# ScalarE's Silu between the two halves of the next expert's high parts

## The chip, the cores and the metric

The kernel runs on one core of one Trainium2 chip. The metric is the time on the device in microseconds, the median of several executions. Engines: TensorE (PE, and PEld for its weight loads), VectorE (DVE), ScalarE (ACT), GpSimd (POOL), and SyncE (SP), which only issues transfers here.

## The reference, cut to what matters

One layer of a streaming encoder over 2080 tokens (2048 and 32) of width 1024. The first part, a mixer of gated convolution and linear recurrence, is not touched. The second is a mixture of 16 experts, each token routed to two of them:

```python
h = jax.nn.silu(jnp.einsum('nd,edf->nef', xt, moe_w1)) * jnp.einsum('nd,edf->nef', xt, moe_w3)
h = h * gates.astype(h.dtype)[..., None]
y = jnp.einsum('nef,efd->nd', h, moe_w2)
...
x = layer_norm(ALPHA * x + hier_moe(x, ...), ln2_g, ln2_b)
```

Each expert's `w1` and `w3` are 1024 x 256, its `w2` is 256 x 1024, all in float32.

## The kernel before

The expert stage, `moe_phase`, goes through the routed tokens in tiles of 128 rows, sorted by expert. One tile is one step; there are 41 here. The float32 products are made of three products of shorter numbers: each operand is split into a high part (a Copy into the short type, on ScalarE) and a low part (the difference, on VectorE), and high x high, high x low and low x high are added up in PSUM.

The weights of an expert come as float32 into one raw buffer for `w1` and `w3` together (`w13_raw`, two halves of 1 MB) and one for `w2`. `hi13` (line 1110) makes the two high halves on ScalarE, `lo13` (line 1116) the low halves on VectorE, `hi2` and `lo2` (lines 1122 and 1126) the same for `w2`. The high and low parts have two buffers, so that an expert is split while the one before it is used: in the first step of each expert (the flag `split`, read from a plan on the chip) the next one's weights are split. That is 15 times, in the steps whose first half starts at 795, 816, 851, 869, 887, 915, 938, 969, 989, 1009, 1031, 1052, 1083, 1113 and 1143 us. The trace names tiles by the memory they lie in: `x_hi<-x_hi_p` on line 1114 is a half of the high part of `w13`, `w_lo<-x_hi_p,x_hi` on line 1119 is a low half, `w_hi<-x_hi_p` on line 1124 and `w_lo<-x_hi_p,w_hi` on line 1128 are the parts of `w2`, and `x_hi_p<-ps_h` on line 1555 is the Silu.

The engines run their steps from queues in program order and meet at semaphores. In step s:

- TensorE: the output product of tile s-1 (line 1439, needs `ht_lo`), the transposes of tile s's hidden rows (line 1476, need `hid`), the turn of tile s+2 (line 1426, needs its rows loaded), the first product of tile s+1 (line 1459, needs the split weights).
- ScalarE: high part of the hidden rows of s-1 (line 1516), high part of tile s+1 (line 1522), its residual copy (line 1529), both halves of `hi13` if split, Silu of tile s (line 1555), the root of a finished tile (line 1534) with a small Silu behind it that brings the table back (line 1560), `hi2` if split.
- VectorE: the low part of the hidden rows (line 1587), the low part of tile s+1 (line 1591), normalising and summing of finished tiles (lines 1668, 1672, 1653, 1656, 1661), the first low half if split, `hid` of tile s (line 1597: Silu x gate x second product), the second low half if split, the addition of output and residual of s-1 (line 1607), `lo2` if split.
- SyncE: the rows of tile s+3 (line 1294), the store of the result of s-1 (line 1307, behind VectorE's addition), a gate load (line 1303), and the raw weights of the expert after the next (line 1272), each part when its low part has been made.

Finished tiles begin to be normalised in the steps from about 966 us on. The steps are partly unrolled and partly in loops (`steps`, line 1211).

Of the kernel before, what the change touches and what calls it, by code (L numbers as in the profile page):

```python
# [1069 lines left out]
class ExpertWeights:  # L1070
# [36 lines left out]
    def raw_half(self, i):  # L1107
        return self.w13_raw[:, i * (KT // 2):(i + 1) * (KT // 2)]

    def hi13(self, act, n, at):  # L1110

        for i in range(2):
            act.wait_ge(self.s_r13[i], n * 16 + 16)
            act.activation(self.half(self.w13_hi, at, i), self.raw_half(i), ACT.Copy).then_inc(self.s_13hi, 1)  # L1114

# [17 lines left out]
def moe_phase(nc, rt, ew, squares, xs_scr, g_scr, o_scr, fin_scr, y_out, w13, w2, ln, consts_in, wreg, x_raw):  # L1133

    with ExitStack() as ctx:
# [75 lines left out]
        def steps(eng, emit, ready=None):  # L1211

            emit(0, 0, 0, 3, None)
            eng.wait_ge(s_plan, 1)
            for s in range(1, 7):
                emit(s, s % 2, s // 2, 3, None)
            eng.wait_ge(s_pairs, 1)
            pairs = eng.value_load(planned[0:1, 0:1], min_val=0, max_val=PLAN // 2 - FTAIL - 3) + (FTAIL + 3)  # L1220
            with eng.Fori(3, PLAN // 2 - FTAIL) as h:
                with eng.If(h < pairs - FTAIL):
                    emit(h * 2 + 1, 1, h, 3, None)
                    emit(h * 2 + 2, 0, h + 1, 3, None)
            if ready:
                ready()

            def pair(tile, h, more):
                emit(h * 2 + 1, 1, h, 3, (None, None, tile(-1)) if more else None)
                emit(h * 2 + 2, 0, h + 1, 3, (tile(1), tile(0), None))  # L1230

            h = pairs - FTAIL
            emit(h * 2 + 1, 1, h, 3, None)
            emit(h * 2 + 2, 0, h + 1, 3, (last_tile(0), None, None))
            for f in range(2):
                pair(lambda n: last_tile(f + n), pairs - (FTAIL - 1 - f), f)
            with eng.Fori(0, (FPAIR - 2) // 2) as i:
                for at in range(2):
                    pair(lambda n: (i * 2 + (2 + at + n), (at + n) % 2, (at + n) % 2, i + (2 + at + n) // 2),
                         i * 2 + (pairs - (FTAIL - 3 - at)), True)  # L1240
            for n in range(2 * FLAST):
                f = FPAIR + n
                emit(pairs * 2 - (2 * FLAST - 1 - n), (n + 1) % 2, pairs - (FLAST - (n + 1) // 2), min(3, 2 * FLAST - 1 - n),
                     (last_tile(f + 1), last_tile(f), last_tile(f - 1)))
            return pairs * 2, pairs

        def last_tile(f):

            at = f - FPAIR
            b = f % 2 if at <= 0 else (2, 1, 0, 2, 3, 4)[at - 1]  # L1250
            used = {2: at // 4, 3: 0, 4: 0}.get(b, f // 2 if at <= 0 else FPAIR // 2 + 1 - b)
            return f, b, f % 2 if f < NT - 2 else f - NT + 4, used
# [4 lines left out]
        def early(s, n):  # L1257
            return isinstance(s, int) and s < n

        def slot(par, h):  # L1260

            return bass.ds(((h + 1) % 2) * 2 + (1 - par), 1)

        def flat(ap):
            return ap.rearrange("p o n -> p (o n)")
# [246 lines left out]
        @block.scalar  # L1512
        def _(act):
            def h_hi(s):
                act.wait_ge(s_th, s + 1)
                act.activation(ht_hi[:], ps_ht[:, 0:FT], ACT.Copy).then_inc(s_hhi, 1)

            def x_hi(s, par):
                act.wait_ge(s_tx, s + 1)
                if not early(s, 2):  # L1520
                    act.wait_ge(s_h, s - 1)
                act.activation(xt_hi[:, par], ps_x[:], ACT.Copy).then_inc(s_xhi, 1)

            def residual(s, par, h):

                act.wait_ge(s_xg[par], h * 16 + 16)
                if not early(s, XS):
                    act.wait_ge(s_ev, s - (XS - 1))
                act.activation(flat(xr[:, slot(par, h)]), xg[:, par], ACT.Copy, scale=ALPHA / 2).then_inc(s_xr, 1)

            def root(tile):
                f, b = tile[0], tile[2] % 2
                act.wait_ge(s_mv, f + 1)
                act.activation(std[:, b:b + 1], mv[:, b, 1:2], ACT.Sqrt, bias=eps[:]).then_inc(s_std, 1)

            def step(s, par, h, left, tiles):
                if early(s, 1):
                    act.wait_ge(s_h, 1)
                    act.activation(sil[:], ps_h[0][:, 0:FE], ACT.Silu).then_inc(s_sil, 1)
                    x_hi(1, 1)  # L1540
                    residual(1, 1, 0)
                    act.wait_ge(s_sil, 1)
                    return
                expert = act.value_load(plan[0:1, 0, bass.ds(s, 1)], min_val=0, max_val=NE - 1)
                split = act.value_load(plan[0:1, 2, bass.ds(s, 1)], min_val=0, max_val=1)
                at = bass.ds((expert + 1) % 2, 1)
                h_hi(s - 1)
                if left:
                    x_hi(s + 1, 1 - par)
                    residual(s + 1, 1 - par, h + par)  # L1550
                with act.If(split):
                    ew.hi13(act, expert + 1, at)
                act.wait_ge(s_h, s + 1)
                act.wait_ge(s_hid, s)
                act.activation(sil[:], ps_h[par][:, 0:FE], ACT.Silu).then_inc(s_sil, 1)
                if tiles and tiles[1]:
                    root(tiles[1])
                    if left:

                        act.activation(idle[:], eps[:], ACT.Silu)  # L1560
                with act.If(split):
                    act.wait_ge(s_o, s)
                    ew.hi2(act, expert + 1, at)
                act.wait_ge(s_sil, 1)
                act.wait_ge(s_sil, s + 1)

            ew.hi13(act, 0, first)
            rt.gate_exp(act, LAST)

            act.wait_ge(rt.s_exp, LAST + 1)  # L1570
            act.activation(idle[:], rt.gex[:, 0, 0:1], ACT.Silu)
            x_hi(0, 0)
            ew.hi2(act, 0, first)
            residual(0, 0, 0)
            last, _ = steps(act, step)
            h_hi(last)
            for f in range(NT - 3, NT):
                root(last_tile(f))
# [337 lines left out]
```

## Time and profile before

| | |
|---|---|
| median of 3 runs | 1240.68 us (1239.52 to 1245.97) |
| the profiled execution | 1238.49 us, its span 1236.8 us |
| granted TensorE clock, mean | 0.972 |
| PE busy | 1131.2 us, 91% |
| DVE busy | 810.0 us, 65% |
| ACT busy | 539.0 us, 44% |
| POOL busy | 187.0 us, 15% |
| DMA | 221.07 MB, 179 GB/s in the mean |

The shares are means over stages with different limits, and a busy PE is not a PE at its peak. The expert stage runs from about 790 us to the end. In a timeline a row gives the start, the duration, the engine, the line and the operation, what it writes and reads, and in brackets the engine's idle time before it with what ended it.

### The profile page before, as it was taken

Reading aid. Unit: us, or ns where it says so; the run is one execution under the profiler, and the core shown is the slowest. Engines: PE = TensorE matmul, PEld = TensorE weight load, DVE = VectorE, ACT = ScalarE, POOL = GpSimd, SP = SyncE. Lnnn points to the kernel's source line nnn. Section 1 sums busy time; section 2 is a strip of 40 time slices with the busy share of each in tenths; the row PEclk is TensorE's granted clock in tenths of the full one; section 3 lists DMA queues with packets and bytes.
Section 4 is the critical chain, followed back from the end, with each engine's and each line's share of the span. In section 5 each row is a group of like instructions: output and inputs, shape, how many; then the busy total and the mean of one; then the engine's idle time right before and its main releaser. Section 6 shows DMA issues by size and latency. Waiting matters only on the chain. (4 is left out here: it accounts for less than half of the span.)

```text
span 1236.8 us, 20763 instructions
## 1 busy us (share of the span) xinstructions
PE 1131.2 (91%) x5734; PEld 999.6 (81%) x5735; DVE 810.0 (65%) x1530; ACT 539.0 (44%) x703; POOL 187.0 (15%) x189
## 2 busy tenths in 40 slices
PE   6999999999999999989999985799998999999980
PEld 6999999999889999878888864578887777777760
DVE  4666453374436457567777766875765788788885
ACT  4465343353336345412332223444644575656530
POOL 1000000010001001102222313406001022122222
PEclk9999999999999999989999988899999999999995
DMA  5332599757983633634444228665756788877654
GB/s 190 115 104 65 124 149 97 88 124 116 98 88 127 272 156 92 198 105 160 138 136 156 95 79 266 216 239 179 300 220 248 273 302 325 347 300 266 234 185 177
DMA packets 86988, 221.07 MB, mean 179 GB/s; under 512 B 18992, under 2 KB 45648, under 8 KB 80656
## 3 DMA queue, kind: packets, MB, share of 16 engines
q1 hardware_dynamic: 57824, 129.90, 32.1%
q0 software_dynamic: 18160, 59.53, 14.4%
q10 hardware_dynamic: 10944, 30.95, 14.0%
q8 instruction: 26, 0.43, 0.2%
q14 instruction: 34, 0.28, 0.1%
HBM read 133.75 MB, written 86.58 MB: 178 GB/s over the span
## 5 line engine op out<-in xcount | busy, mean ns | idle before, releaser
L1459 PE MATMUL ps_h<-x_hi,xt_hi 128*128 x320 | 128.7, 402 | 2.3 <-issue 1.4
L1459 PE MATMUL ps_h<-x_hi,xt_lo 128*128 x320 | 125.1, 391 | 0.0
L1459 PE MATMUL ps_h<-w_lo,xt_hi 128*128 x320 | 124.8, 390 | 0.0
L287 PE MATMUL ps_vb_c<-x_hi,w_hi 128*128 (+1 forms) x320 | 115.2, 360 | 9.8 <-DVE x_lo L461 9.8
L287 PE MATMUL ps_vb_c<-x_hi,w_lo 128*128 (+1 forms) x320 | 114.4, 358 | 0.0
L287 PE MATMUL ps_vb_c<-x_lo,w_hi 128*128 (+1 forms) x320 | 113.8, 356 | 0.0
L287 PE MATMUL ps_va_b<-x_hi,w_lo 128*128 (+1 forms) x320 | 112.7, 352 | 0.0
L287 PE MATMUL ps_va_b<-x_hi,w_hi 128*128 (+1 forms) x320 | 112.6, 352 | 0.0
L287 PE MATMUL ps_va_b<-x_lo,w_hi 128*128 (+1 forms) x320 | 111.8, 349 | 0.0
L1119 DVE TENSOR_TENSOR w_lo<-x_hi_p,x_hi 128x2048 f32 (+1 forms) x32 | 73.1, 2288 | 6.4 <-ACT x_hi L1114 4.7
L1459 PEld LDWEIGHTS ps_h<-x_hi,xt_hi 128*128 128x128 f32 x320 | 60.1, 188 | 18.3 <-issue 6.9
L476 DVE SCALAR_TENSOR_TENSOR xc<-vb,par,xc 128x416 f32<-128x416 f32 (+1 forms) x60 | 39.1, 652 | 52.3 <-ACT xc L348 48.5
L287 PEld LDWEIGHTS ps_vb_c<-x_hi,w_hi 128*128 128x128 f32 x320 | 61.4, 192 | 11.4 <-issue 8.6
L1459 PEld LDWEIGHTS ps_h<-x_hi,xt_lo 128*128 128x128 f32 x320 | 60.0, 188 | 12.8
L1607 DVE TENSOR_TENSOR w_lo_p<-ps_o,w_hi_p 128x512 f32<-128x512 f32 x82 | 52.7, 685 | 26.9 <-PE ps_o L1439 26.8
L1459 PEld LDWEIGHTS ps_h<-w_lo,xt_hi 128*128 128x128 f32 x320 | 60.1, 188 | 11.6
L995 ACT ACTIVATE x_lo<-ps_r_i 128x1024 fp32r<-128x1024 f32 x17 | 17.5, 1028 | 115.1 <-PE ps_r_i L922 115.1
L1114 ACT ACTIVATE x_hi<-x_hi_p 128x2048 f32 (+1 forms) x32 | 59.7, 1907 | 7.8 <-PEq L801 4.2
L287 PEld LDWEIGHTS ps_vb_c<-x_hi,w_lo 128*128 128x128 f32 x320 | 61.5, 192 | 1.0
L287 PEld LDWEIGHTS ps_vb_c<-x_lo,w_hi 128*128 128x128 f32 x320 | 61.4, 192 | 0.8
L1439 PE MATMUL ps_o<-w_hi,ht_hi 128*128 x164 | 52.8, 404 | 9.3 <-DVE ht_lo L1587 5.3
L208 POOL DMA_DIRECT2D w_raw<-in_w_in x15 | 7.9, 529 | 351.0 <-DVE w_lo L447 342.8
(356 smaller groups left out, 2709.0 us busy)
## 6 DMA issues: line engine op xcount, KB each, us to landing
x_hi_p<-in_w SPq DMA_DIRECT2D x48, 1024.0 KB
o_scr<-x_raw ACTq DMA_DIRECT2D x42, 512.0 KB
w_lo_p<-xs_scr SPq DMA_DIRECT2D x41, 512.0 KB
o_scr<-w_lo_p SPq DMA_DIRECT2D x41, 512.0 KB
w_raw<-in_w_in POOLq DMA_DIRECT2D x19, 512.0 KB, 3.7
xs_scr<-x_raw ACTq DMA_DIRECT2D x17, 512.0 KB
x_raw<-in_x_t SPq DMA_DIRECT2D x20, 416.0 KB, 3.5
x_hi_p<-y_scr SPq DMA_DIRECT2D x16, 512.0 KB, 4.3
```

Source lines behind the costliest of these rows:

```text
L208: pool.dma_start(w_raw[:, i % 2], w_in[bass.ds(j * MT + i, 1)].rearrange("o p k n -> p (o k) n")).then_inc(s_wraw[i % 2], 16)
L287: mm = pe.matmul(ps[i][:, 0:CHUNK], w[:, i, k], x[:, k, bass.ds(c * CHUNK, CHUNK)], start=(k == 0 and n == 0), stop=(k == KT - 1 and n == 2))
L476: dve.scalar_tensor_tensor(out=xc[:, 0:n], in0=vb[:, k:k + n], scalar=col(CB0 + k), in1=xc[:, 0:n], op0=ALU.mult, op1=ALU.add).then_inc(s_ ...
L995: act.activation(x1_hi[par], ps_t, ACT.Copy).then_inc(s_x1t, 1)
L1114: act.activation(self.half(self.w13_hi, at, i), self.raw_half(i), ACT.Copy).then_inc(self.s_13hi, 1)
L1119: eng.tensor_tensor(self.half(self.w13_lo, at, i), self.raw_half(i), self.half(self.w13_hi, at, i).bitcast(F32), ALU.subtract).then_inc(se ...
L1439: mm = pe.matmul(ps_o[f][:], x[:, k], w[:, bass.ds(at, 1), k, f * 512:f * 512 + 512].rearrange("p o n -> p (o n)"), start=(k == 0 and n == ...
L1459: mm = pe.matmul(ps_h[par][:], x[:, par, k], w[:, bass.ds(at, 1), k].rearrange("p o n -> p (o n)"), start=(k == 0 and n == 0), stop=(k == ...
L1607: ins = dve.tensor_tensor(out[:, par, c], ps_o[f][:], flat(xr[:, slot(par, h), c]), ALU.add)
```

## The change

`hi13` takes the halves that it is to make as an argument. The step makes half 0 ahead of the Silu and half 1 behind it, under a second test of the same flag. The root, its table loads and `hi2` stay behind both. VectorE, TensorE and the queues of SyncE and GpSimd are as they were.

```diff
-    def hi13(self, act, n, at):
-
-        for i in range(2):
+    def hi13(self, act, n, at, halves=(0, 1)):
+
+        for i in halves:
             act.wait_ge(self.s_r13[i], n * 16 + 16)
             act.activation(self.half(self.w13_hi, at, i), self.raw_half(i), ACT.Copy).then_inc(self.s_13hi, 1)
...
                 with act.If(split):
-                    ew.hi13(act, expert + 1, at)
+                    ew.hi13(act, expert + 1, at, (0,))
                 act.wait_ge(s_h, s + 1)
                 act.wait_ge(s_hid, s)
                 act.activation(sil[:], ps_h[par][:, 0:FE], ACT.Silu).then_inc(s_sil, 1)
+                with act.If(split):
+                    ew.hi13(act, expert + 1, at, (1,))
                 if tiles and tiles[1]:
                     root(tiles[1])
```

## Rows read from the trace of the kernel before

**Rows 1.** Busy time by stretch: PE, PEld, DVE, ACT, POOL, clock, DMA share, GB/s.

```profile
866.00:930.00 64.00, 64.00 (x317) 53.58 (x316) 42.89 (x44) 34.99 (x37) 0.00 (x0) 1.00 0.69 258
...
1110.00:1160.00 50.00, 47.84 (x231) 38.96 (x232) 41.98 (x49) 32.23 (x36) 12.19 (x11) 1.00 0.72 256
```

**Rows 2.** Waits, 960 to 1200 us: us in total, times, longest.

```profile
PEld ps_ht L1476 <- DVE hid L1597: 9.8, 14, 1.3
...
DVE hid L1597 <- ACT x_hi_p L1555: 7.4, 4, 3.5
...
PE ps_x L1426 <- DMA w_lo_p<-xs_scr: 6.9, 7, 1.5
```

**Rows 3.** Line 1114's instructions: count, ns min/median/max, first and last start.

```profile
L1114 ACT ACTIVATE x_hi<-x_hi_p x32: 1892/1907/1924, 765.2 to 1144.7; 128x2048 f32 x30, 128x2048 fp32r<-128x2048 f32 x2
```

**Rows 4.** Timeline of ScalarE, the split step at 868 us.

```profile
868.66 3.71 ACT L1114 ACTIVATE x_hi<-x_hi_p 128x2048 f32 x2
872.28 0.38 ACT L1555 ACTIVATE x_hi_p<-ps_h 128x256 f32<-128x256 f32 x1
```

**Rows 5.** Timeline of VectorE in the same step.

```profile
870.89 2.29 DVE L1119 TENSOR_TENSOR w_lo<-x_hi_p,x_hi 128x2048 f32 x1 [1.61 <-ACT x_hi L1114]
873.09 0.48 DVE L1597 SCALAR_TENSOR_TENSOR hid<-x_hi_p,gate,ps_h 128x256 f32<-128x256 f32 x1
873.50 2.29 DVE L1119 TENSOR_TENSOR w_lo<-x_hi_p,x_hi 128x2048 f32 x1
875.71 1.28 DVE L1607 TENSOR_TENSOR w_lo_p<-ps_o,w_hi_p 128x512 f32<-128x512 f32 x2
877.67 2.29 DVE L1128 TENSOR_TENSOR w_lo<-x_hi_p,w_hi 128x2048 f32 x1 [0.68 <-ACT w_hi L1124]
880.44 0.42 DVE L1587 TENSOR_TENSOR ht_lo<-ps_ht,ht_hi 128x256 fp32r<-128x256 f32 x1 [0.47 <-issue]
```

**Rows 6.** Timeline of TensorE, the output product behind it.

```profile
881.39 0.63 PE L1439 MATMUL ps_o<-w_hi,ht_hi 128*128 x2
```

**Rows 7.** Timeline of VectorE and of TensorE, where an output product waits.

```profile
831.57 0.42 DVE L1587 TENSOR_TENSOR ht_lo<-ps_ht,ht_hi 128x256 fp32r<-128x256 f32 x1 [1.16 <-issue]
...
832.39 1.07 PE L1439 MATMUL ps_o<-w_hi,ht_hi 128*128 x2 [2.63 <-DVE ht_lo L1587]
```

**Rows 8.** Timeline of ScalarE, a split step with a root.

```profile
1117.20 0.39 ACT L1555 ACTIVATE x_hi_p<-ps_h 128x256 f32<-128x256 f32 x1 [0.56 <-PE ps_h L1459]
1117.61 1.28 ACT L1534 ACT_TABLE_LOAD   x1
1118.90 0.29 ACT L1534 ACTIVATE std<-mv,eps 128x1 f32<-128x1 f32 x1
1119.21 1.28 ACT L1560 ACT_TABLE_LOAD   x1
...
1120.62 1.90 ACT L1124 ACTIVATE w_hi<-x_hi_p 128x2048 f32 x1
```

**Rows 9.** Timeline of VectorE in the same step and the next.

```profile
1122.74 2.29 DVE L1128 TENSOR_TENSOR w_lo<-x_hi_p,w_hi 128x2048 f32 x1 [0.26 <-ACT w_hi L1124]
...
1129.59 0.48 DVE L1597 SCALAR_TENSOR_TENSOR hid<-x_hi_p,gate,ps_h 128x256 f32<-128x256 f32 x1
```

**Rows 10.** Timeline of TensorE, the transposes behind that `hid`.

```profile
1130.12 0.44 PE L1476 MATMUL ps_ht<-consts_sb,hid 128*128 128x128 f32 x2 [0.82 <-DVE hid L1597]
```

**Rows 11.** Timeline of ScalarE, the split step at 1009 us.

```profile
1012.92 1.92 ACT L1114 ACTIVATE x_hi<-x_hi_p 128x2048 f32 x1 [1.89 <-DMA x_hi_p<-in_w]
1014.74 0.36 ACT L1555 ACTIVATE x_hi_p<-ps_h 128x256 f32<-128x256 f32 x1
```

**Rows 12.** Timeline of VectorE in the same step.

```profile
1015.46 0.48 DVE L1597 SCALAR_TENSOR_TENSOR hid<-x_hi_p,gate,ps_h 128x256 f32<-128x256 f32 x1 [0.90 <-ACT x_hi_p L1555]
```

**Rows 13.** Timeline of SyncE's issues: gate load, the next weights.

```profile
1041.24 0.35 SPq L1303 DMA_DIRECT2D gate<-g_scr  x1
1043.95 1.48 SPq L1272 DMA_DIRECT2D x_hi_p<-in_w  x3
```

## The prediction

> **What bounds the kernel now.** The edit lies in the expert stage alone, from 790 us to 1200 us of the span, so I read views of that stage only. First the windows [rows 1]: the matmul engine is busy 64.00 of 64 us between 866 and 930 us, and 47.84 of 50 us between 1110 and 1160 us. In the first stretch TensorE is the bound and VectorE (42.89 of 64) follows it; in the second VectorE has risen to 41.98 of 50, because each step also normalises a finished tile, and TensorE has holes. Then the waits of 960 to 1200 us [rows 2] tell who makes the holes: the transposes of the hidden rows wait for VectorE's `hid` 14 times, 9.8 us in all, and the turn of the next tile waits for the load of its rows 7 times, 6.9 us. VectorE's `hid` waits for ScalarE's Silu only 4 times there, 7.4 us, mostly in steps without a split. So three things take turns as the bound: TensorE's own work, the chain over VectorE, the transfers.
>
> The halves that the change takes apart are 30 of the 32 instructions of line 1114 [rows 3], in 15 steps: every expert but the first is split in the first step of the expert before it. Each takes 1.91 us.
>
> **What the change can gain.** Silu is issued behind one half in place of two. It gains only if the second half holds it back. In the split step at 869 us the halves run from 868.66 to 872.37 and Silu starts at 872.28 [rows 4], 0.03 us after the matmuls it needs have ended: nothing to gain. So it is, within 0.1 us, in 11 of the 15 steps. At 1009 us it waits 1.89 us for its weights, and Silu starts at 1014.74 [rows 11] where its matmuls had ended near 1012.8; `hid` then waits 0.90 us [rows 12]. At 851, 938 and 1031 us Silu is late too, by 0.8, 3.7 and 1.2 us, but VectorE is still on the first low half and `hid` would start at most 0.1 us earlier. What 1009 us gives is 0.9 us on `hid`, and the tensor engine then waits for the rows of its next tile anyway, which [rows 2] lists as the longer kind of wait. I take 0 us for the gain.
>
> **What it costs, first part: the low half that follows.** VectorE subtracts the second half directly behind `hid` (873.50) [rows 5]. After the change that half is made only behind Silu: 872.66, plus 1.91, plus the 0.3 us from a ScalarE end to a VectorE start (the first half ends at 870.57 and its low half starts at 870.89), is about 874.8, so 1.25 us later. The addition of the result moves from 875.71 to 876.95 and ends at 878.25. The low part of the second weights waited for ScalarE until 877.67, so it moves only 0.5 us, to 878.15. Next `ht_lo` at 880.44 follows: to 880.9, ending 881.35. The output matmuls start at 881.39 with no idle time [rows 6], and where they do wait for `ht_lo` they start 0.4 us behind its end (831.99 to 832.39 [rows 7]), so the slack was 0.1 us and TensorE loses 0.4 us. The same working gives 0.65 us at 851, 0.5 at 887, and nothing at 915 (slack 1.0 us) nor at 795, 816 and 938, where VectorE comes to the second half 1 us or more after it would be there. Sum of this part: 0.65 + 0.4 + 0.5 = 1.5 us. Nothing catches it up, since TensorE is the bound there.
>
> **Second part: the root.** From 969 us on most split steps carry a tile. Behind Silu then stand a table load, the root, a table load back, a tiny Silu, and the high part of the second weights: 1117.20, 1117.61, 1118.90, 1119.21 and 1120.62 [rows 8], with no idle time among them. The moved half stands ahead of that chain, and each of the five moves by 1.91 less the 0.1 us that two activations overlap: 1.8 us. ScalarE's chain thus ends at 1124.3 in place of 1122.5. The low part of the second weights started at 1122.74, having waited 0.26 us for ScalarE [rows 9]; it goes to 1124.55. On VectorE `ht_lo`, `xt_lo`, two normalising passes and `hid` follow without a hole, so `hid` goes from 1129.59 to 1131.4, and the transposes that waited 0.82 us for it [rows 10] go from 1130.12 to 1131.9. That is 1.8 us for the whole. Queued behind that chain on ScalarE stand the high parts of the hidden rows and of the next tile; they are late by the same 1.8 us, still ahead of the VectorE work that reads them. The steps at 969 and 989 us read alike: 1.8 us each. At 1052 us it is 1.2 us, because TensorE had 0.5 us in hand. At 1031 us 0.5 us and at 1009 us 0: Silu comes earlier there by 1.2 and 1.8 us and pays for the half. Two later split steps have no root: 0.8 us at 1083 and 0.2 at 1143, by the first part's working. Sum: 3 x 1.8 + 1.2 + 0.5 + 0 + 0.8 + 0.2 = 8.1 us.
>
> **Transfers.** SyncE issues the next weights 2.7 us behind the gate load (1041.24 to 1043.95) [rows 13], which follows the result's store, so these move with VectorE's addition (0 to 1.2 us a step), less than `hid` does. Loads of rows thus come early relative to TensorE, and part of its 6.9 us of waiting [rows 2] is filled. Following the two chains step by step, only the longest, 1.4 us near 1080, is open when the delay arrives; elsewhere `hid` comes last. I take off 1.1 us.
>
> **Tables and branches.** The moved half is a Copy and runs now in split steps between Silu and table load with neither; I add no load. The load takes 1.28 us in the trace and the next activation starts 0.01 us behind its end [rows 8]. The Trainium skill, "ScalarE: Activation LUTs", section "What ACT_TABLE_LOAD costs", gives about 2.66 us for a switch with its drain; the trace shows 1.28, and by the page the chain would be 2.8 us longer before and after alike (an estimate), the difference the same. The second condition adds a branch on ScalarE in 40 steps. No row shows one behind a Silu. On VectorE branches behind a 0.48 us instruction leave no hole [rows 5]. Its bound from below is 0; from above 0.3 us in each of the 15 split steps, 4.5 us. I take 0, as that row is nearest.
>
> Sum: 1.5 + 8.1 - 1.1 = 8.5 us. The profiled execution took 1238.5 us, 2.2 under the median of the runs, 1240.7. By the profiled one the result is 1247.0, by the median 1249.2. I forecast 1249 us.
>
> **Rivals.**
> *The transfers hide it.* If the tile stage is paced by the loads of rows (the chain that ended last goes over them several times) and not by `hid`, the second part vanishes into the 6.9 us and the first part remains: 1240.7 + 1.5 to 3, about 1243. For it speaks that the transfers follow the addition, which is hardly late in rooted steps; against it the 14 waits for `hid`.
> *Faster, through the late half.* If the second half of the raw weights often lands over 1.8 us behind the first, Silu leaves a wait that the rest doesn't feel: 1.0 us each at 1009, 1031 and, if the queue shifts so, two steps more, and the cost of the root chain is repaid by the same amount. It decides from a wait of 1.8 us before the half; one row of 15 reaches it now. Time 1238, 0.2% faster.
> *More than the moved work.* A branch that stands on ScalarE's path behind each Silu, 0.3 us by 15, up to 4.5 us: 1253.7. A table load more in each of the 15 regions, if the compiler can't see which table is in place, is 1.28 x 15 = 19 us at most, of which perhaps a third lies on the path: 1255. Against it: no load stands in the region that held both halves. The Trainium skill, same title, section "Table sets: the hidden batching unit", has copy in every set and a load put only before an activation that needs one, which would give no load.
>
> **How the numbers follow.** Forecast 0.55, hidden by transfers 0.27, faster 0.06, more than the moved work 0.12. A measurement of this kernel tells 0.5%, 6.2 us, from no change, so slower begins at 1246.9. Of the forecast four fifths lie above it, with the third rival nearly whole and little of the first: slower 0.58. Same 0.37: nearly all the first rival, a fifth of the forecast and the faster one, whose gain is under the bound. Faster 0.05, if that gain came in most of the steps. The forecast alone spans 1245 to 1253; the range takes in the first rival's 1241 and the 4.5 us of branches: 1240 to 1256.
>
> **What the profile after should show.** Silu at the end of its matmuls in all 15 steps, and the two halves apart. At 869 the second low half 1.2 us behind `hid`. In rooted steps ScalarE's second weights 5.2 in place of 3.4 us behind Silu, VectorE's wait for them near 2 us, and TensorE's waits for `hid` between 960 and 1200 us risen from 9.8 by some 6 us, those for rows fallen. Wrong if `hid` waits stay and the end moves under 3 us; wrong in sign if TensorE's total of waits falls.

## The result and the profile after

The changed kernel took 1249.05 us in the median (1245.09 to 1255.03, 18 runs), the kernel before on the same chip 1241.27 us (1232.77 to 1249.17, 18 runs). The ratio is 1.0064, with a 95% interval of 1.0046 to 1.0082: 7.8 us slower. Forecast were 1249 us and 8.5 us more. Measured once more, where the kernel before takes 1252.3 us (e10 below), the ratio is 1.0060 (1.0033 to 1.0087).

The profiled execution of after took 1244.52 us, its span is 1242.8. It is not to be set against the 1236.8 of before as a whole: it reached the expert stage 6.3 us earlier (`hid` of step 1 starts at 796.32 in place of 802.61), and it won that time in a part of the program in which both kernels are alike. So all comparisons below go by stages, counted from there. By the tile stage I mean the stretch in which finished tiles are normalised: from the `hid` of step 17 to that of step 40, the last.

The page of after (part 1), and its windows for the stretches of [rows 1] (moved to where the same steps stand); the columns are those of [rows 1].

```profile
PE 1131.8 (91%) x5734; PEld 998.4 (80%) x5735; DVE 810.9 (65%) x1530; ACT 540.7 (44%) x703; POOL 187.6 (15%) x189
```

```profile
863.00:927.00 64.00, 62.69 (x305) 51.64 (x304) 40.30 (x41) 32.91 (x34) 0.00 (x0) 1.00 0.66 239
1113.00:1163.00 50.00, 47.53 (x228) 38.46 (x226) 40.82 (x46) 31.21 (x34) 11.22 (x11) 1.00 0.71 251
```

The work is the same, the number of activations too (703). TensorE had no hole in 64 us of the first stretch and has now 1.3 us of them (part of that is chance, as the part on the late low half below shows).

Who waits for whom in the tile stage, first of after (959 to 1205 us), then what answers to it in before beside [rows 2] (960 to 1200 us): us in total, times, longest.

```profile
DVE w_lo L1128 <- ACT w_hi L1124: 8.0, 6, 1.4
...
PE ps_x L1426 <- DMA w_lo_p<-xs_scr: 7.7, 6, 1.7
PE ps_ht L1476 <- DVE hid L1599: 6.8, 9, 1.4
PE ps_o L1439 <- DVE ht_lo L1589: 3.5, 3, 1.2
```

```profile
PE ps_ht L1476 <- DVE hid L1597: 4.6, 8, 0.9
...
DVE w_lo L1128 <- ACT w_hi L1124: 1.9, 3, 0.8
```

VectorE waited 1.9 us for the high part of the second weights and now waits 8.0 us in 6 waits: the six split steps with a root. Behind that TensorE waits for `hid` longer, and its output product now waits for `ht_lo`, which it did nowhere in this stretch before. The row that the prediction read (9.8 us in 14 waits, [rows 2]) is that of the weight loads, PEld; it is 12.7 us in after. TensorE's matmuls themselves waited 4.6 us for `hid` and now wait 6.8.

The split step with a root that [rows 8 to 10] show, in after; ScalarE:

```profile
1120.11 0.38 ACT L1555 ACTIVATE x_hi_p<-ps_h 128x256 f32<-128x256 f32 x1 [2.40 <-issue]
1120.42 1.92 ACT L1114 ACTIVATE x_hi<-x_hi_p 128x2048 f32 x1
1122.36 1.28 ACT L1534 ACT_TABLE_LOAD   x1
...
1125.37 1.90 ACT L1124 ACTIVATE w_hi<-x_hi_p 128x2048 f32 x1
```

VectorE in the same step and the next:

```profile
1121.47 0.47 DVE L1599 SCALAR_TENSOR_TENSOR hid<-x_hi_p,gate,ps_h 128x256 f32<-128x256 f32 x1
1122.65 2.29 DVE L1119 TENSOR_TENSOR w_lo<-x_hi_p,x_hi 128x2048 f32 x1 [0.70 <-ACT x_hi L1114]
1124.86 1.28 DVE L1609 TENSOR_TENSOR w_lo_p<-ps_o,w_hi_p 128x512 f32<-128x512 f32 x2
1127.50 2.29 DVE L1128 TENSOR_TENSOR w_lo<-x_hi_p,w_hi 128x2048 f32 x1 [1.36 <-ACT w_hi L1124]
1129.71 0.42 DVE L1589 TENSOR_TENSOR ht_lo<-ps_ht,ht_hi 128x256 fp32r<-128x256 f32 x1
...
1133.83 0.47 DVE L1599 SCALAR_TENSOR_TENSOR hid<-x_hi_p,gate,ps_h 128x256 f32<-128x256 f32 x1
```

TensorE, where it needs what these make:

```profile
1130.57 0.72 PE L1439 MATMUL ps_o<-w_hi,ht_hi 128*128 x2 [1.21 <-DVE ht_lo L1589]
...
1134.36 0.44 PE L1476 MATMUL ps_ht<-consts_sb,hid 128*128 128x128 f32 x2 [0.78 <-DVE hid L1599]
```

The moved half stands between the Silu and the table load. From the Silu's start to the second weights' high part it is 5.26 us (1120.11 to 1125.37) where it was 3.42 [rows 8]. From one `hid` to the next it is 12.36 us where it was 10.98.

To see which steps grew, I took the start of every `hid` (one a step) in both traces and wrote down by how much the interval to the next one grew. Two pairs of traces are there: the first, and the pair e9 and e10. Two more lines are of experiments below: e2 moves the half only in the steps with a root and e1 only in the others, and e5 and e6 are before and after with thin loads of weights. The split steps of the tile stage, named by their first half in before:

```text
split step at          969   989  1009  1031  1052  1083  1113  1143
root in it             yes   yes   yes   yes   yes    no   yes    no
predicted, us          1.8   1.8   0.0   0.5   1.2   0.8   1.8   0.2
after less before     +1.8  +1.3  +0.6  +0.2  +1.5  +0.8  +1.4  +0.3
e10 less e9           +1.8  +2.0  +1.7  +0.9  +1.6  +0.2  +1.5  +0.3
e2 less e1            +1.8  +1.9  +0.5  +1.0  +1.3  -1.4  +1.6  -0.3
e6 less e5            +1.4  +1.3  +1.3  +1.3  +2.0   0.0  +1.0  +0.3
```

The signs of e2 less e1 turn where they should: in the two steps without a root it is e1 that moves the half. The intervals rest on rows such as those of the step at 969 us, before and after:

```profile
974.56 0.48 DVE L1597 SCALAR_TENSOR_TENSOR hid<-x_hi_p,gate,ps_h 128x256 f32<-128x256 f32 x1
...
984.87 0.46 DVE L1597 SCALAR_TENSOR_TENSOR hid<-x_hi_p,gate,ps_h 128x256 f32<-128x256 f32 x1
```

```profile
971.62 0.47 DVE L1599 SCALAR_TENSOR_TENSOR hid<-x_hi_p,gate,ps_h 128x256 f32<-128x256 f32 x1
...
983.76 0.46 DVE L1599 SCALAR_TENSOR_TENSOR hid<-x_hi_p,gate,ps_h 128x256 f32<-128x256 f32 x1
```

### The profile page after: what moved, and what is told of

Same layout as the page of the kernel before. It is cut to its first block and busy times, and to the rows that moved or that the text cites. A ratio compares the mean times of both kernels' runs of the same rounds, so it can differ in the third digit from the quotient of the medians.

```text
span 1242.8 us, 20818 instructions
## 1 busy us (share of the span) xinstructions
PE 1131.8 (91%) x5734; PEld 998.4 (80%) x5735; DVE 810.9 (65%) x1530; ACT 540.7 (44%) x703; POOL 187.6 (15%) x189
## 5 line engine op out<-in xcount | busy, mean ns | idle before, releaser
L287 PEld LDWEIGHTS ps_va_b<-x_hi,w_lo 128*128 128x128 f32 x320 | 60.1, 188 | 0.8
```

Of the source, the lines that this page charges most:

```text
L287: mm = pe.matmul(ps[i][:, 0:CHUNK], w[:, i, k], x[:, k, bass.ds(c * CHUNK, CHUNK)], start=(k == 0 and n == 0), stop=(k == KT - 1 and n == 2))
```

## The experiments

The times of the kernel before differ by chip: 1231.39 us in the median beside e1 to e4, 1252.25 beside e5 to e8, 1252.3 beside e9 to e12. Ratios go by the kernel before on the same chip. The edits of e1 to e4, e11 and e12 are shown against the kernel after; those of e5 and e7 against before, and e6 and e8 make them in after.

```text
kernel                                          ratio to before (95% interval)
e1  moved only in the 9 steps without a root    1.0015 (0.9987 to 1.0044)
e2  moved only in the 6 steps with a root       1.0037 (1.0011 to 1.0062)
e3  not moved, two tests of the flag            1.0021 (0.9992 to 1.0049)
e4  a quarter moved in place of a half          1.0008 (0.9981 to 1.0036)
e5  before, thin loads of w13                   0.9910 (0.9869 to 0.9950)
e6  after, thin loads of w13                    0.9967 (0.9939 to 0.9994)
e7  before, no root and no table loads          0.9995 (0.9969 to 1.0021)
e8  after, no root and no table loads           1.0026 (0.9998 to 1.0053)
e9  before once more                            1.0016 (0.9981 to 1.0051)
e10 after once more                             1.0060 (1.0033 to 1.0087)
e11 both halves moved                           1.0335 (1.0293 to 1.0378)
e12 after, the addition ahead of the low half   1.0018 (0.9988 to 1.0047)
```

An interval is about 3.5 us wide to each side, so that single kernels of e1 to e4 are told apart poorly; where the text needs more it goes by the traces. There is one trace of each kernel. The columns: whether the half is moved in the steps without and with a root; the six intervals behind the rooted split steps, summed; VectorE's waits for the high part of the second weights in the tile stage; the three intervals from the `hid` of step 12 to that of step 15, that is behind the splits at 887 and 915 us; and the first 16 steps, from the `hid` of step 1 to that of step 17.

```text
          moved: no root, root   six rooted   waits, us (times)   steps 12-15   first 16
before           no     no         65.0          1.9 (3)             33.0         159.9
e9               no     no         65.0          2.8 (5)             32.9         159.6
e3               no     no         64.8          1.4 (3)             32.9         163.2
e7 (no root)     no     no         63.2          0.2 (1)             32.9         162.2
e5 (thin)        no     no         63.8          none                33.0         159.7
e1               yes    no         65.7          2.8 (5)             34.6         163.2
e2               no     yes        73.8          7.5 (6)             32.9         163.9
after            yes    yes        71.8          8.0 (6)             34.0         163.2
e10              yes    yes        74.4          8.1 (6)             34.1         163.4
e6 (thin)        yes    yes        72.2          8.0 (6)             33.0         161.0
e8 (no root)     yes    yes        65.3          none                34.4         164.0
e4 (a quarter)   yes    yes        68.0          5.2 (5)             33.1         160.9
e12 (addition)   yes    yes        70.9          5.2 (5)             33.5         163.5
```

The rooted steps divide cleanly: 63.2 to 65.7 us in the six kernels that leave the half where it was there, 71.8 to 74.4 in the four that move it whole and keep the root and the place of the addition, and 65.3 in the one that moves it but has no table loads. So do steps 12 to 15, with full loads and the addition in its place: 32.9 to 33.0 us where no half is moved there, 34.0 to 34.6 where a whole one is. The first 16 steps as a whole do not divide at all.

**e1 and e2, one part of the change each.** `late` is `not (tiles and tiles[1])` in e1 and `bool(tiles and tiles[1])` in e2:

```diff
-                    ew.hi13(act, expert + 1, at, (0,))
+                    ew.hi13(act, expert + 1, at, (0,) if late else (0, 1))
...
-                with act.If(split):
-                    ew.hi13(act, expert + 1, at, (1,))
+                if late:
+                    with act.If(split):
+                        ew.hi13(act, expert + 1, at, (1,))
```

> The half is moved behind the Silu only in steps without a root, 9 of the 15. Theory of the two parts (the low half that follows, and the root chain): the first part alone, 1.5 us in the steps at 851, 869 and 887 and 1.0 us in those at 1083 and 1143, so 2.5 us over before (+0.2%). Rival, a cost of branches: up to 9 x 0.3 = 2.7 us more. Rival, transfers hide the second part: the same 1.5 to 2.5 us here.

> The half is moved only in the 6 split steps with a root. Theory: the root chain and the high part of the second weights start 1.8 us later, VectorE's low part waits for it, and the transposes wait for the hidden rows: 6 us over before (+0.5%), and in the steps at 969 and 989 each 1.8 us. Rival, transfers pace the tile stage: 0 to 1 us, with the waits for the rows of a tile shrinking by what those for the hidden rows grow.

Measured by the ratios: 1.8 us (interval -1.6 to 5.4) and 4.6 us (1.4 to 7.6). Only e2 is clear of no change. Both fit what the two parts were to cost, and their sum of 6.4 us fits the whole. The intervals overlap, so the runs alone don't show that the rooted steps cost more. The traces do, step by step: the six rooted intervals are 65.7 us in e1 and 73.8 in e2. VectorE's waits in the tile stage, e1 first, then e2:

```profile
DVE w_lo L1128 <- ACT w_hi L1124: 2.8, 5, 0.8
```

```profile
DVE w_lo L1128 <- ACT w_hi L1124: 7.5, 6, 1.4
```

The tile stage as a whole doesn't show it: it takes 249.5 us in e1, 248.2 in e2 and 240.5 in e3. e1 moves the half in only two steps of it and still stands 9 us above e3, in other steps, where rows of a tile or halves of raw weights land late. Totals of a stage differ that much by chance; the intervals behind the changed steps don't.

**e3, the branch.**

```diff
                 with act.If(split):
                     ew.hi13(act, expert + 1, at, (0,))
+                with act.If(split):
+                    ew.hi13(act, expert + 1, at, (1,))
...
-                with act.If(split):
-                    ew.hi13(act, expert + 1, at, (1,))
```

> Both halves ahead of the Silu as before, but under two tests of the flag in place of one. Theory: 0 us, branches lie under the halves. Rival, more than the moved work: up to 0.3 us in each of 15 steps, 4.5 us (+0.36%).

2.6 us (-1.0 to 6.0): it decides nothing. It leaves room for 0 as for the rival's 4.5 us. The traces speak more plainly. In e3 the six rooted intervals are 64.8 us against 65.0, with 1.4 us of waits for the second weights against 1.9. In after the moved half starts at 1120.42, under the Silu that ends at 1120.49, so the branch in front of it costs no time on ScalarE there; and in the steps that have a root and no split, where the branch lies between the Silu and the table load, the load starts 0.01 or 0.02 us behind the Silu's end in both kernels (once 0.10 in after).

**e4, a smaller dose.** Half 1 in two instructions of two slices each, the first ahead of the Silu; `s_13hi` is raised behind the second.

```diff
+    def quarter(self, act, n, at, i):
+        q, lo = KT // 4, (2 + i) * (KT // 4)
+        if i == 0:
+            act.wait_ge(self.s_r13[1], n * 16 + 16)
+        ins = act.activation(self.w13_hi[:, at, lo:lo + q].rearrange("p o k n -> p (o k) n"), self.w13_raw[:, lo:lo + q], ACT.Copy)
+        if i:
+            ins.then_inc(self.s_13hi, 1)
...
                     ew.hi13(act, expert + 1, at, (0,))
+                    ew.quarter(act, expert + 1, at, 0)
...
-                    ew.hi13(act, expert + 1, at, (1,))
+                    ew.quarter(act, expert + 1, at, 1)
```

> The second half is made in two instructions of 128x1024, the first ahead of the Silu and the second behind it, so that 1.0 us of work is moved in place of 1.9. Theory: the root chain moves 0.95 us in place of 1.8 and the second low half is hardly late: 3 to 3.5 us over before. Were the cost a matter of the order alone (branch, semaphore), it would be the whole 8 us; were it transfers, 1 us.

1.0 us (-2.3 to 4.4), where 3 to 3.5 were expected, which the interval holds too: less than the 7.8 us of the whole half, so the cost grows with the length of what is moved. In the trace the six rooted intervals grew by about 3 us (68.0 against 65.0) and the waits for the second weights stand between the two, 5.2 us.

**e11, a double dose.** Both halves behind the Silu.

```diff
-                with act.If(split):
-                    ew.hi13(act, expert + 1, at, (0,))
...
-                    ew.hi13(act, expert + 1, at, (1,))
+                    ew.hi13(act, expert + 1, at, (0, 1))
```

> Both halves behind the Silu, so 3.8 us of work is moved in place of 1.9. Theory: in rooted steps the root chain moves 3.7 us and the first low half, which stands ahead of the hidden rows on VectorE, now waits for the Silu and a half: 2.2 us more on the hidden rows in every split step where TensorE is the bound. Over before 25 to 45 us (+2 to +3.6%). A cost that came from the added branch alone would stay at 8.

42 us (37 to 47), at the upper end of what was expected. Waits in the tile stage (992 to 1263 us of this trace):

```profile
DVE w_lo L1119 <- ACT x_hi L1114: 26.0, 8, 3.7
...
PE ps_ht L1476 <- DVE hid L1597: 23.6, 14, 2.6
```

VectorE waits for the halves, and the transposes behind it wait for `hid`. With e4 that is a row of three doses: 1, 8 and 42 us. It rises faster than the work moved. The waits show why: the first low half stands ahead of `hid` and the second behind it.

**e5 and e6, without the load on the queues.** Each half of the raw first weights loads 1 of its 4 slices.

```diff
+            if half is not None:
+                raw, src = raw[:, 0:1], src[:, 0:1]
             eng.dma_start(raw, src).then_inc(done, 16)
```

> The kernel before, but each half of the raw first weights loads 1 of its 4 slices of rows (256 KB in place of 1 MB); the other slices are what lies in the buffer, so the experts compute with partly wrong weights, at the same number of instructions. Halves then never come late and the rows of a tile have no queue ahead. Theory: TensorE's 6.9 us of waits for rows go, and half of it turns into waits for the hidden rows: 4 to 6 us faster than before. Rival, transfers pace the tile stage: 7 us and more.

> The kernel after with the same thin loads (same part of the computation wrong). Compared with e5. Theory of the two parts: nothing is hidden by transfers any more and no Silu is freed from a late half, so the cost rises from 8.5 to about 11 us over e5. Rival, transfers hide part of the cost only by chance: 8. Rival, the loss comes through the transfers (weights and rows asked for later): it goes with them, 2 us or less over e5.

e5 is 11 us faster than before, more than the 4 to 6 expected and in the range of the rival (7 us and more): the loads do pace part of the kernel before. e6 stands 0.57% or 7 us above e5 (5.2 us by the medians, 1242.27 and 1247.45), not the 11 of the theory; that is nearer the 8 of the first rival, that transfers hide part of the cost only by chance, and not the 2 or less of the second. In the traces the tile stage grew from 232.6 to 241.1 us, 8.5 us. Waits there, e5 first, then e6:

```profile
PE ps_ht L1478 <- DVE hid L1599: 6.1, 9, 0.9
```

```profile
DVE w_lo L1128 <- ACT w_hi L1124: 8.0, 6, 1.4
PE ps_ht L1478 <- DVE hid L1601: 7.4, 9, 1.2
...
PE ps_o L1441 <- DVE ht_lo L1591: 6.7, 6, 1.7
```

No wait for rows is left in either. The same 8.0 us in 6 waits for the second weights stand there as in after, and the output products wait 6.7 us for `ht_lo`. So the second part exists without any wait for rows. Before the tile stage, on the other hand, nothing is lost in the steps at 869, 887 and 915 us: the intervals between `hid` there differ by under 0.1 us from those of e5.

**e7 and e8, without the table loads.** The root becomes a Copy, the small Silu behind it is left out.

```diff
-                act.activation(std[:, b:b + 1], mv[:, b, 1:2], ACT.Sqrt, bias=eps[:]).then_inc(s_std, 1)
+                act.activation(std[:, b:b + 1], mv[:, b, 1:2], ACT.Copy).then_inc(s_std, 1)
...
-                    if left:
-
-                        act.activation(idle[:], eps[:], ACT.Silu)
```

> The kernel before, with the root of the variance of the expert stage replaced by a Copy and the small Silu behind it left out, so that no table is loaded there (the last normalisation divides by the variance in place of its root). Theory: ScalarE's chain in rooted steps is 2.8 us shorter, VectorE's waits for the second weights (0.8 us at most a step) go: 2 to 4 us faster than before.

> The kernel after without the root and its table loads (the same part of the computation changed). Compared with e7. Theory: with the chain short, the high part of the second weights waits for the output product and no longer for the moved half, so the second part of the cost goes and only the late low half stays: 3 to 4 us over e7 in place of 8.5 us. Rival, the late low half is the whole cause: 8 us over e7. Rival, transfers: as in the unchanged pair.

e8 stands 0.31%, 3.9 us, above e7 (6.0 by the medians), where 3 to 4 were expected; the intervals of the two overlap. The traces tell more. VectorE's waits in the tile stage, e7 first, then e8:

```profile
DVE w_lo L1119 <- ACT x_hi L1114: 0.7, 1, 0.7
DVE w_lo L1128 <- ACT w_hi L1124: 0.2, 1, 0.2
```

```profile
DVE w_lo L1119 <- ACT x_hi L1114: 6.7, 8, 1.3
```

The wait for the second weights is gone in e8, as the theory has it, and only the late low half is left, in all 8 split steps. The six rooted intervals grew by 2.1 us (63.2 to 65.3) where they grew by 6.8 and 9.4 us with the tables in, the tile stage by 2.3 (243.5 to 245.9) where it grew by 7.1 and 7.7. e7 itself was no faster than before, against the 2 to 4 us that I expected: the table loads alone are covered.

**e9 and e10, both kernels again.** No edit.

> The kernel before once more, for a second trace of it. All theories: its own time. It tells how far two traces of one kernel differ in the expert stage: I expect the loads of rows and the late halves to move single steps by up to 1.5 us, and the stage as a whole by 3 us or less.

> The kernel after once more, on the chip of e9. Theory: 7 to 9 us over before, with VectorE's waits for the high part of the second weights again near 8 us in 6 waits, and TensorE's output products waiting for the low part of the hidden rows 3 times or more in the tile stage. Rival, a chance placement of code or a transfer made the difference: another size of the step, and other waits.

1.0016 for before against itself (0.9981 to 1.0051), 1.0060 for after. In the traces the first 16 steps take 159.9 and 159.6 us in the two of before, 163.2 and 163.4 in those of after. The tile stage is 236.7 and 240.8 against 243.8 and 248.5: two traces of one kernel lie over 4 us apart there, as much as half of the effect, so that the close agreement of the 7.1 and 7.7 us that the pairs give is in part luck. Waits in e10's tile stage:

```profile
DVE w_lo L1128 <- ACT w_hi L1124: 8.1, 6, 1.4
...
PE ps_o L1439 <- DVE ht_lo L1589: 5.7, 5, 1.2
PE ps_x L1426 <- DMA w_lo_p<-xs_scr: 5.5, 4, 2.4
DVE w_lo L1119 <- ACT x_hi L1114: 2.7, 5, 0.8
```

**e12, the addition ahead of the second low half.** The kernel after, on VectorE:

```diff
+                evict(s - 1, 1 - par, h - (1 - par))
                 with dve.If(split):
                     ew.lo13(dve, expert + 1, at, (1,))
-                evict(s - 1, 1 - par, h - (1 - par))
```

> The kernel after, with VectorE's addition of output and residual ahead of the second low half in place of behind it. Theory, as it stands after e5 and e6: outside the rooted steps the loss comes through SyncE, which asks for weights and rows behind that addition, and this gives it back: TensorE's waits for rows before 965 us go (1.2 us in the profile of after), 1 to 2 us less than e10. The rooted steps keep their cost, since the high part of the second weights is as late as in e10. If the loss outside the rooted steps came through the late low half itself, it would not be less than e10.

1252.52 us in the median where e10 has 1258.46: 5.9 us less, not 1 to 2, and no longer told from before. The two intervals to before overlap (0.9988 to 1.0047 and 1.0033 to 1.0087), so the size of this is rough. Waits in the tile stage:

```profile
DVE w_lo L1128 <- ACT w_hi L1124: 5.2, 5, 1.1
PE ps_x L1426 <- DMA w_lo_p<-xs_scr: 2.2, 1, 2.2
```

Outside it the waits for rows are gone (1.2 us in after, 0.7 in e10), as expected; the first 16 steps are no shorter all the same (163.5 and 163.4 us), because this trace has the longest of the ScalarE stalls of the last section. But the tile stage too fell, from 248.5 to 243.2 us: the waits for rows there from 5.5 to 2.2 us, those for the second weights from 8.1 to 5.2. VectorE does the addition in the time in which it would stand idle for the half, and SyncE asks for the next weights and rows earlier. Which of the two gives more I did not separate.

No version here beats before by more than its interval, apart from those that leave work out.

## Why the prediction was right, point by point

**What bounds.** Right: TensorE where there is no tile, `hid` and the rows in turn where there is.

**The gain.** I took 0. At 1009 us `hid` came 1.0 us earlier in the first pair and 0.7 in the second, as worked out (0.9), and 0.6 to 1.7 us were lost one step later. In the second pair the half at 1052 us was late too (1.67 us in e9) and `hid` there came 1.3 us earlier in e10, with 1.6 us lost behind it. Nowhere else did an earlier Silu help.

**The first part, the late low half.** The step that carried it failed, and of its size the traces show only a part. The half is late as worked out: at the step of 869 us VectorE waits for it.

```profile
867.13 0.47 DVE L1599 SCALAR_TENSOR_TENSOR hid<-x_hi_p,gate,ps_h 128x256 f32<-128x256 f32 x1
868.78 2.29 DVE L1119 TENSOR_TENSOR w_lo<-x_hi_p,x_hi 128x2048 f32 x1 [1.17 <-ACT x_hi L1114]
870.99 1.28 DVE L1609 TENSOR_TENSOR w_lo_p<-ps_o,w_hi_p 128x512 f32<-128x512 f32 x2
872.19 2.28 DVE L1128 TENSOR_TENSOR w_lo<-x_hi_p,w_hi 128x2048 f32 x1
874.38 0.42 DVE L1589 TENSOR_TENSOR ht_lo<-ps_ht,ht_hi 128x256 fp32r<-128x256 f32 x1
```

But "Next `ht_lo` at 880.44 follows" was wrong. In before `ht_lo` stood 0.47 us behind the end of the low part, idle with nothing to wait for [rows 5]. That gap was slack: now `ht_lo` starts 2.19 us behind the start of the low part, where it had been 2.77, and TensorE's output product starts without idle time. 0 us came this way: the light pair e5 and e6 shows 0 in the same steps, over the two steps around the split at 851 us before and after both take 19.45 us, and the interval behind the split at 887 is 9.20 and 9.16.

What did cost is the other way out of the late addition. SyncE's requests stand behind it. After the split at 887 us the next request for the rows of a tile goes out 1.3 us later, counted from the `hid` of the step ahead of it (882.30 in before, 877.66 in after), and TensorE then meets rows that have not landed; in before it had no idle time there. The request in before, the request in after, and TensorE in after:

```profile
902.25 0.34 SPq L1294 DMA_DIRECT2D w_lo_p<-xs_scr  x1
```

```profile
898.90 0.34 SPq L1294 DMA_DIRECT2D w_lo_p<-xs_scr  x1
```

```profile
908.06 1.09 PE L1426 MATMUL ps_x<-consts_sb,w_lo_p 128*128 128x128 f32 x8 [0.30 <-DMA w_lo_p<-xs_scr]
```

The interval from this step to the next is 9.40 or 9.41 us in the six traces in which the half is not moved there, and 10.15 to 10.68 in after, e10, e8 and e1. It is 9.4 again in e12, which puts the addition first, and in e6 with its thin loads: that shows the cause. In after the wait itself, 0.30 us, is less than half of what the interval grew by (0.74 us). With the two intervals behind it the growth is 1.0 to 1.7 us, behind splits where I had 0.5 (at 887) and nothing (at 915).

The longer wait for rows in after, in the step at 869 us, is not shown to be the change's. After first, then e7:

```profile
870.02 1.09 PE L1426 MATMUL ps_x<-consts_sb,w_lo_p 128*128 128x128 f32 x8 [0.88 <-DMA w_lo_p<-xs_scr]
```

```profile
874.21 1.09 PE L1426 MATMUL ps_x<-consts_sb,w_lo_p 128*128 128x128 f32 x8 [1.23 <-DMA w_lo_p<-xs_scr]
```

e7 moves no half and e2 moves none in these steps, and they wait 1.23 and 1.28 us at the same place; before and e9 don't wait.

I had written that these requests are later by 0 to 1.2 us, and then counted the rows as early because `hid` would be later still. Where TensorE is the bound, `hid` is not later. The first 16 steps grew by 3.3 us in the first pair and 3.8 in the second, where 1.5 was forecast. But e7, e3 and e2, which leave the half alone there, take 162.2, 163.2 and 163.9 us, as much as after (163.2) and e10 (163.4). So only the 1.0 to 1.7 us above are shown to come from the change. The rest lies mostly in the wait at 869 us, in the clock (0.8 and 0.7 us) and in a stall of ScalarE (1.2 us net in e10), and kernels without the change have these as well. Whether the first part as a whole is more than the 1.5 us forecast stays open.

**The second part, the root chain.** Right in mechanism and nearly in size: 8.1 us forecast less 1.1 for transfers, 7.1 and 7.7 us in the tile stage of the two pairs. In the six rooted steps alone, 7.1 us of the forecast, it is 6.8 and 9.4 us, 8.1 between e2 and e1 and 8.3 between e6 and e5. The table by steps above follows the forecast to within 0.5 us in the first pair but for 1009. There it missed 0.6, and 1.7 in the second, where the half had not been so late. Where the 1.8 us of 989 and 1113 came out as 1.3 and 1.4, the same slack ahead of `ht_lo` took the rest (0.58 and 0.43 us idle in before, none in after). e8 shows the cause: without the table loads the wait for the second weights vanishes, and with it most of the growth, which is 2.1 us in the rooted steps. Where TensorE notices the delay was forecast in part only. I expected its waits for `hid` to rise by some 6 us from 9.8 and those for rows to fall. The first rose by 2.9 us (9.8 to 12.7) in the first pair and 1.7 (10.4 to 12.1) in the second, and most of the new waiting stands one consumer earlier on the same VectorE chain, at the output product that needs `ht_lo` (3.5 and 5.7 us). Those for rows rose in the first pair (6.9 to 7.7) and fell in the second (7.8 to 5.5).

**Transfers.** Taking 1.1 us off was about right for the sum, by luck. I had the transfers as relief alone; in e12, with the requests earlier, the waits for rows in the tile stage are 3.3 us less than in e10, which makes it likely, from one trace of each, that they carry a part of the cost there too. e5 and e6 show that the larger part stands without waits for rows.

**The rivals.** That transfers hide the second part is refuted by both measurements of after and by e6. Faster through the late half: seen at one step in both pairs, 0.7 to 1.0 us, and at one more in the second, 1.3 us, and lost again behind it. More than the moved work: no table load was added (the stage has 14 and 13 of them in both kernels, and the page counts 703 instructions of ScalarE as before); the branch is not decided by the times of e3, and no trace shows one on ScalarE's path by more than 0.1 us, where the rival had 0.3.

**The sum.** 8.5 us forecast, 7.8 us measured by the ratio of medians. The size of the larger term is right by its mechanism. That the total fits as well is partly luck, since the first part took another way than forecast and its size is not settled. The profiled pairs show 10.4 and 11.5 us from the `hid` of step 1 to the last, 3 to 5 us more than the medians do, so single profiles overstate the effect here, by the chance terms above.

## What to carry to other kernels

An instruction moved "behind" another on its own queue is ahead of all that follows there: read the chain behind it to its first consumer, here a root between two table loads and a copy that VectorE waits for. An idle gap marked as issue ahead of a late consumer may be slack and takes up a delay of its own size. And where a step is late, follow all its consumers, the queue that asks for the next transfers too: an addition that no engine misses can cost a late row two steps later, and with the addition ahead of the wait the median was back near that of before. And before a growth is put down to an edit, look at the same steps in variants that do not touch them: here three of those were as slow in the first 16 steps as the changed kernel.

## What the runs showed of the hardware that I had not expected

ScalarE stalls between the first and second activation of step 6, the last step written out ahead of the loop, with the same program there in all kernels, and differently from one execution to the next. The activation of the next tile there, in e9 and in e12:

```profile
854.32 1.03 ACT L1522 ACTIVATE xt_hi<-ps_x 128x1024 fp32r<-128x1024 f32 x1 [0.49 <-issue]
```

```profile
861.06 1.03 ACT L1522 ACTIVATE xt_hi<-ps_x 128x1024 fp32r<-128x1024 f32 x1 [4.27 <-remote]
```

0.5 us in one, 4.3 us in the other; 0.51 us in after and 2.70 in e10, the same kernel; 2.90 in e3. It is up to half of the effect that was to be measured, though the next step takes back about 1 us of it (over two steps e10 loses 1.2 us and e12 2.8). What makes it is not shown.

The granted clock behind a stall of TensorE differs too. TensorE stood idle for about 4 us near 941 us in before (near 937 in after). Windows of before, then of after, from that stall's end; the third figure from the right is the clock:

```profile
941.00:943.00 2.00, 1.55 (x4) 1.27 (x5) 2.00 (x2) 0.49 (x2) 0.74 (x1) 0.70 0.27 42
943.00:945.00 2.00, 2.00 (x6) 1.59 (x5) 2.00 (x3) 0.00 (x0) 0.33 (x1) 0.50 0.69 242
945.00:947.00 2.00, 2.00 (x15) 1.72 (x15) 1.65 (x3) 0.67 (x1) 0.00 (x0) 0.94 0.00 0
```

```profile
937.00:939.00 2.00, 1.39 (x3) 1.16 (x4) 2.00 (x2) 0.66 (x1) 0.64 (x1) 0.50 0.18 36
939.00:941.00 2.00, 2.00 (x6) 1.56 (x5) 2.00 (x3) 0.00 (x0) 0.69 (x1) 0.50 0.73 248
941.00:943.00 2.00, 2.00 (x6) 1.41 (x6) 1.24 (x1) 0.00 (x0) 0.00 (x0) 0.52 0.06 14
```

It is 0.50, the 1.2 GHz level, for part of the output product in before and for all of it in after, which took 5.4 us (937.61 to 943.06) where before took 4.6 (941.45 to 946.07). It is chance and not the change: behind the same stall of 4.0 to 4.1 us it takes 5.5 us in e3 and e7, which move nothing, and 4.5 in e12.
